# A one-core transformer stack of 18 streamed weight phases: attention by pairs of heads, sums of squares from one folded block, third PSUM pairs, and another order on VectorE

## The chip, the cores and the metric

The kernel runs on one core of one Trainium2 chip. The metric is the time of one execution on the device, in microseconds (us). The kernel before takes 1295.09 us, the median of three runs (1294.28 to 1296.41).

The engines are named as in the profile: PE is TensorE (matmuls, with its weight loads listed apart as PEld), DVE is VectorE, ACT is ScalarE, POOL is GpSimd and SP is SyncE, which only issues DMAs here.

## The reference

The sequence has 256 tokens, the model 1024 columns, everything in fp32. Cut to the order of the work:

```python
def first_block(x, ...):
    x = x + 0.5 * swiglu(rms_norm(x, ffn1_norm), ffn1_w_gate, ffn1_w_up, ffn1_w_down)    # gu0, down0 (2752 wide)
    h = rms_norm(x, mix_norm)
    u = h @ w_in                                                                         # w_in (and the k tiles of gqa)
    f_out = fourier_mixer(u[..., :512], fnet_w, fnet_b)
    a_out = gqa_attention(u[..., 512:1024], u[..., 1024:1152], u[..., 1152:], q_norm, k_norm)   # 8 q heads of 64, 2 kv heads
    x = x + jnp.concatenate([f_out, a_out], axis=-1) @ w_out                             # w_out
    x = x + 0.5 * swiglu(rms_norm(x, ffn2_norm), ...)                                    # gu1, down1
    return rms_norm(x, final_norm)

def second_block(x, mem, positions, ...):
    # layer 0
    x = x + short_conv_mixer(rms_norm_2(x, ...), conv_w_in, conv_w, conv_w_out)          # conv_in, conv_out
    x = x + mem_cross_attention(rms_norm_2(x, ...), rms_norm_2(mem, ...), ...)           # mem0 (4 heads of 256), mem_o0
    x = x + swiglu_2(rms_norm_2(x, ...), ...)                                            # gu2, down2 (2816 wide)
    k_blk, v_blk, k_mean = shared_kv(x, ...)
    # layer 1
    x = x + moba_attention(rms_norm_2(x, ...), ...)                                      # moba (8 heads of 128, causal), moba_o
    x = x + mem_cross_attention(...)                                                     # mem1, mem_o1
    x = x + swiglu_2(...)                                                                # gu3, down3
    return rms_norm_2(x, norm_final)
```

With 256 tokens there is one key block, so `moba_attention` comes down to causal attention over the 256 tokens.

## The kernel before

**Tiles and phases.** Activations lie transposed in SBUF: `x` as 8 blocks of 128 columns by 256 tokens. The weights come once from HBM as 1 MB tiles (8 blocks k of 128 rows by 256 columns) in the order of the table `STREAM`; the comments above name the phases. A tile goes through rings of three: SP loads it into `raw`, ACT rounds it (L772, "hi"), DVE makes what the rounding left (L1057, the "split", "lo"). Activations, too, are kept as a rounded half and a rest. PE then multiplies in two parts: with hi, 512 columns at a time against both halves of the activations (L400), then with lo, 256 columns against the rounded half (L404, L430). Tiles whose outputs must lie with tokens on partitions (values, `value_tile`) use L448, L451 and L454. At the full clock a tile of 16 + 16 matmuls takes PE some 5.6 us.

**Order.** Nothing is scheduled at run time: each engine's program is written out, and semaphores join them. `after(t)` says where ACT rounds tile t+3 and DVE splits tile t+2. `PAIRS` gives each output tile one of the PSUM bank pairs A, B, C (and DD); `OUT` and `EMPTIED` turn that into counts which PE waits for before it writes the pair again. In the attentions, `PIECES` says which k blocks of which later tile PE does while a unit's softmax runs on ACT and DVE: list 0 ahead of the transposes of the probabilities (L637), list 1 between these and the values (L655). `AHEAD` tiles are done before the first unit.

**Attention.** A unit is a head: scores (L616), maxima on DVE, exponentials on ACT (L885), normalising on DVE (L1276), transposes on PE, a copy of the transposed probabilities on ACT ("turned copy"), values on PE, rounding on ACT (L923) and the rest on DVE (L1283). The grouped attention's eight q heads have 64 dimensions each, two to a 128-row block; their scores are issued for two heads together, the rest of the work for one head at a time, and a unit's value matmuls compute 128 columns of which 64 are kept.

**Norms.** The normalised activations are `xn`: x times a gain, rounded by ACT (L811), with the rest by DVE (L1066). The token's factor is applied later, to a product. For it ACT squares x into `work` (L815), POOL folds blocks 2–3 and 4–5 onto 0–1 (L392), PE sums over partitions and the blocks 0, 1, 6, 7 by one-column matmuls (L487, `sums`), DVE takes the inverse root and writes a diagonal, and PE spreads this over all partitions (L495, `spread_diagonal`). The sums stand in the next phase's tile 1, the spread in its tile 2 (`norm`).

**Residuals.** `stream` is DVE's program beside w_out, conv_out, mem_o0, moba_o and mem_o1: for each of four tiles two adds to x (L1071, L1072), the rest of the pair before, then a split.

## Time and profile before

| | |
|---|---|
| runs | 1295.09 us median, 1294.28 to 1296.41 |
| the profiled execution | 1296.04 us, span 1294.0 us |
| PE busy in the span | 1268.7 us (98%), 7566 instructions |
| DVE, ACT, POOL busy | 912.4 us (71%), 659.2 us (51%), 65.4 us (5%) |
| HBM | 219.52 MB read, 170 GB/s over the span |

The span runs from the first to the last instruction on the core; 2.0 us of the profiled execution lie around it. PE's busy share is nearly full, so a change pays in two ways: PE has less to execute, or one of its few waits goes. A row of the timeline has the start, the duration, the engine and line, the operation, what it writes and reads, its size and count, and in brackets how long the engine was idle before it and which instruction's end let it go. A row's duration for several matmuls overlaps the next row by some 0.1 us; the start of the next row is the better end.

### The profile page before, as it was taken

The page shows a single profiled execution, that of the slowest core. Times are in us where ns is not written, and L with a number is a line of the kernel's source. Part 1 is how long each engine was busy: PE and PEld are TensorE (multiplying, and loading weights), DVE is VectorE, ACT ScalarE, POOL GpSimd, SP SyncE. Part 2 cuts the span into 40 slices and gives each one's busy share as a digit, 9 for nine tenths or more (in the row PEclk, how much of TensorE's full clock was granted, in tenths as well). Part 3 has the DMA queues.
Part 4 walks back from the last instruction along what each step waited for, and adds up shares of the span by engine and source line. Part 5 has one row for each costly group of instructions (what it writes and reads, how often), then busy time and mean ns, then how long its engine had stood idle before and what let it go on. Part 6 is the DMA issues. An engine that isn't in the chain of part 4 may idle for free.

```text
span 1294.0 us, 18331 instructions
## 1 busy us (share of the span) xinstructions
PE 1268.7 (98%) x7566; PEld 1123.5 (87%) x7566; DVE 912.4 (71%) x1280; ACT 659.2 (51%) x868; POOL 65.4 (5%) x41
## 2 busy tenths in 40 slices
PE   8999999999999999999999999999989999999997
PEld 7888889878888887888888888889988888888886
DVE  6777856677777855897558777669867647777843
ACT  6655543365555543545446555544545445555532
POOL 1000000001000000431001000010001001000000
PEclk9999999999999999999999999999999999999998
DMA  8565653224455662455336455644435434555550
GB/s 309 176 215 190 228 195 129 68 98 171 162 191 192 217 206 101 173 183 195 130 130 229 170 189 195 223 169 141 153 113 181 167 126 163 182 184 189 197 192 33
DMA packets 51299, 221.75 MB, mean 171 GB/s; under 512 B 4337, under 2 KB 5649, under 8 KB 30737
## 3 DMA queue, kind: packets, MB, share of 16 engines
q1 hardware_dynamic: 50496, 219.47, 48.9%
q8 instruction: 60, 0.98, 0.3%
q10 hardware_dynamic: 720, 1.12, 0.3%
q14 instruction: 23, 0.18, 0.0%
HBM read 219.52 MB, written 1.05 MB: 170 GB/s over the span
## 4 chain that ended last, share of the span: by engine, by line
PE 84%; DVE 12%; ACT 2%; issue 1%; POOL 1%; DMA 1%; SPq 0%; DVEq 0%; ACTq 0%
PE bank L400 45%; PE bank L430 19%; PE bank L404 7%; DVE wt L1057 4%; PE bank L421 3%; PE bank L451 2%; PE bank L487 2%; PE bank L655 2%; PE bank L454 1%; PE bank L616 1%; PE bank L448 1%; DVE scratch L1276 1%; ACT scratch L885 1%; DMA raw<-weights 1%; DVE scratch L1141 0%
## 5 line engine op out<-in xcount | busy, mean ns | idle before, releaser
L1057 DVE TENSOR_TENSOR wt<-raw,wt 128x2048 fp32r<-128x2048 f32 x202 | 462.5, 2293 | 70.1 <-ACT wt L772 69.7
L772 ACT ACTIVATE wt<-raw 128x2048 fp32r<-128x2048 f32 x202 | 386.0, 1911 | 129.6 <-PE bank L404 106.1
L400 PE MATMUL bank<-xn,wt 128*128 128x512 f32 x1712 | 418.1, 394 | 4.8 <-DVE xn L1066 4.3
L400 PEld LDWEIGHTS bank<-xn,wt 128*128 128x128 f32 x1712 | 314.4, 189 | 67.3 <-DVE xn L1066 6.8
L400 PE MATMUL bank<-h,wt 128*128 128x512 f32 (+1 forms) x1024 | 254.1, 395 | 2.2 <-DVE h L1470 1.1
L430 PEld LDWEIGHTS bank<-xn,wt 128*128 128x128 f32 x1856 | 239.2, 191 | 9.4
L430 PE MATMUL bank<-xn,wt 128*128 128x256 f32 x1856 | 242.7, 283 | 0.0
L400 PEld LDWEIGHTS bank<-h,wt 128*128 128x128 f32 (+1 forms) x1024 | 186.0, 188 | 41.9 <-issue 3.6
L1141 DVE TENSOR_TENSOR scratch<-bank,rest 128x512 f32<-128x512 f32 x98 | 67.7, 691 | 92.3 <-ACT rest L784 91.9
L848 ACT ACTIVATE h<-scratch 128x256 fp32r<-128x256 f32 x88 | 36.8, 419 | 154.5 <-DVE scratch L1172 154.5
L784 ACT ACTIVATE rest<-bank 128x512 f32<-128x512 f32 x114 | 67.7, 594 | 87.2 <-PE bank L430 86.9
L404 PEld LDWEIGHTS bank<-h,wt 128*128 128x128 f32 (+1 forms) x704 | 92.2, 191 | 7.9 <-issue 2.6
L404 PE MATMUL bank<-h,wt 128*128 128x256 f32 (+1 forms) x704 | 96.8, 285 | 0.0
L392 POOL TENSOR_TENSOR work<-work 128x512 f32<-128x512 f32 x18 | 38.9, 2164 | 790.8 <-ACT work L815 790.5
L1071 DVE SCALAR_TENSOR_TENSOR x<-bank,x 128x512 f32<-128x512 f32 (+1 forms) x40 | 25.4, 635 | 53.4 <-PE bank L404 31.5
L1153 DVE TENSOR_TENSOR scratch<-scratch,r_x 128x512 f32<-128x512 f32 x86 | 59.9, 697 | 2.9
L811 ACT ACTIVATE xn<-x,vec 128x256 fp32r<-128x256 f32 x64 | 29.0, 500 | 57.0 <-DVE x L1072 57.0
L430 PEld LDWEIGHTS bank<-h,wt 128*128 128x128 f32 x384 | 50.8, 191 | 2.7
L430 PE MATMUL bank<-h,wt 128*128 128x256 f32 x384 | 51.8, 282 | 0.0
L1283 DVE TENSOR_TENSOR h<-bank,h 64x256 fp32r<-64x256 f32 (+2 forms) x24 | 12.3, 512 | 42.5 <-ACT h L923 42.4
L1172 DVE TENSOR_TENSOR scratch<-scratch 128x256 f32<-128x256 f32 x88 | 36.9, 419 | 4.7 <-ACT scratch L846 4.7
L846 ACT ACTIVATE scratch<-scratch 128x256 f32<-128x256 f32 x88 | 35.7, 406 | 5.5 <-DVE scratch L1153 5.3
(176 smaller groups left out, 1037.3 us busy)
## 6 DMA issues: line engine op xcount, KB each, us to landing
raw<-weights SPq DMA_DIRECT2D x158, 1024.0 KB, 4.9
raw<-weights SPq DMA_DIRECT2D x92, 512.0 KB, 5.2
k_t<-mem_t SPq DMA_DIRECT2D x2, 1024.0 KB, 7.7
raw<-weights SPq DMA_DIRECT2D x4, 256.0 KB, 6.9
x<-x_t ACTq DMA_DIRECT2D x4, 256.0 KB, 6.9
out_t<-work SPq DMA_DIRECT2D x4, 256.0 KB, 2.3
v_s<-fourier SPq DMA_DIRECT2D x2, 256.0 KB, 5.2
con<-consts SPq DMA_DIRECT2D x1, 385.5 KB, 9.8
```

Source lines behind the costliest of these rows:

```text
L392: pool.tensor_tensor(work[:, 0:2, :], work[:, 0:2, :], work[:, pair(b), :], ALU.add).then_inc(folded, 1)
L400: return pe.matmul(out, hi, a.rearrange("p a s -> p (a s)"), start=first, stop=False, skip_group_check=True)
L404: return pe.matmul(out[:, S:2 * S], lo, a[:, 0, :], start=False, stop=last, skip_group_check=True)
L421: pe.matmul(out[:, m, 0:S], w[:, 0, m * KB + k, :], a[:, k, i, :], start=k == i == 0, stop=False, skip_group_check=True)
L430: mm = pe.matmul(home, w[:, 1, m * KB + k, :], a[:, k, 0, :], start=False, stop=k == KB - 1, skip_group_check=True)
L772: act.activation(wt[t % RING][:, 0], raw[t % RING][:], ACT.Copy).then_inc(weight_hi, 1)
L784: act.activation(rest_s[i % 3][:], src, ACT.Copy).then_inc(rest_copied, 1)
L848: act.activation(h[0:rows, j, 0, :], gate, ACT.Copy).then_inc(h_rounded, 1)
L1057: dve.tensor_tensor(wt[t % RING][:, 1], raw[t % RING][:], wt[t % RING][:, 0].bitcast(F32), ALU.subtract).then_inc(weight_lo, 1)
L1141: e = dve.tensor_tensor(dst, pair_banks(name, j)[:, :, 0:S], rest_s[i % 3][:], ALU.add)
L1153: dve.tensor_tensor(dst, dst, both(r), ALU.mult).then_inc(drained, 1)
L1172: dve.tensor_tensor(gate, gate, up, ALU.mult).then_inc(whole, 1)
```

## The change

- **Sums of squares.** POOL folds all eight blocks onto one: three adds of 128x512 and one of 128x256 for each of nine norms. `sums` has then one block, two matmuls for eight. They stand at block 5 of tile 1, no longer at block 1.
- **Grouped attention by pairs.** The values of the two heads of a block are two sets of 64-row outputs in one bank, ACT rounds and DVE takes the rest once for 128 rows, and `PIECES` is cut anew. ACT does the exponentials of the next pair before the second turned copy. DVE does maxima and normalising of the first two heads ahead of tile 0's products (before: these products first).
- **Bank pairs.** Tile 2 of w_out, mem_o0, moba_o and mem_o1 writes pair C. A gate or up tile frees its pair at DVE's first add, and in gu1 to gu3 that add of tile 0 stands ahead of the inverse root.
- **`stream`.** Split, then the rest of the same pair; so the third rest stands ahead of the fourth add.
- **Convolution.** The two spreads stand at tiles 2 and 3, block 1 (before: tiles 1 and 2, block 5), and DVE adds tile 0 before it waits for the first. conv_out does blocks 0 to 5 of its tiles 0 and 1 first, then 6 and 7 of both.
- **Moba's value tiles.** With hi both halves of the activations are multiplied, and only what uses lo waits for the split (before: the rounded activations with hi and lo first, so the whole tile waited).
- **Memory attentions.** A tile's `after` stands straight behind the tile's part; mem1 begins with its value tile 0.
- **Others.** The exponential's table is loaded by a small activation after down0, before mem0 and after down2. The loads of x go out on SP's queue between the quarters of the first tile. ACT's squares of `mem` are spread over four tiles of gu0.

```diff
 PAIRS = [
...
-    ("w_in", [B, C, A, B, A]), ("gqa", [A, B, A, B]), ("w_out", [A, B, A, B]),
+    ("w_in", [B, C, A, B, A]), ("gqa", [A, B, A, B]), ("w_out", [A, B, C, A]),
...
-    "gqa": {0: ([(1, 0, 4)], [(1, 4, 6)]), 1: ([], [(1, 6, 8), (2, 0, 2)]), ...
+    "gqa": {0: ([(1, 0, 4)], [(1, 4, 7)], [(1, 7, 8), (2, 0, 2)]), 1: ([], [(2, 2, 6)], [(2, 6, 8), (3, 0, 1)]),
+            2: ([], [(3, 1, 5)], [(3, 5, 8)]), 3: ([], [(O0, 0, 4)], [(O0, 4, 6), (O1, 0, 2)], [(O0, 6, 7), (O1, 2, 7)])},
...
             for i, name in enumerate(FOLDED):
-                for b in (1, 2):
+                for b in range(1, KP):
                     pool.wait_ge(squared, KP * SUM[name] + b + 1)
...
                     pool.tensor_tensor(work[:, 0:2, :], work[:, 0:2, :], work[:, pair(b), :], ALU.add).then_inc(folded, 1)
+                pool.wait_ge(folded, KP * i + KP - 1)
+                pool.tensor_tensor(work[:, 0, :], work[:, 0, :], work[:, 1, :], ALU.add).then_inc(folded, 1)
...
-                blocks = [0, 1, 6, 7] if name in FOLD else list(range(KB))
+                blocks = [0] if name in FOLD else list(range(KB))
...
-                    return {1: {1: lambda: sums(name)}}
-                return {1: {1: lambda: sums(name)}, 2: {1: lambda: spread_factor(name)}}
+                    return {1: {5: lambda: sums(name)}}
+                return {1: {5: lambda: sums(name)}, 2: {1: lambda: spread_factor(name)}}
...
+            def narrow_values(t, out, a, w, beside, ks):
+                if ks[0] == 0:
+                    pe.wait_ge(weight_hi, t + 1)
...
+                            pe.matmul(o[n], a[:, k, i, tok[n]], w[:, 0, :, k, :], start=k == i == 0, stop=False, skip_group_check=True)
+                if ks[0] == 0:
+                    pe.wait_ge(weight_lo, t + 1)
...
+            def grouped_attention(ready):
...
+                for p in range(4):
+                    pieces("gqa", p, 0, ready)
+                    turn(2 * p)
+                    if p < 3:
+                        scores(p + 1)
+                    pieces("gqa", p, 1, ready)
+                    turn(2 * p + 1)
+                    pieces("gqa", p, 2, ready)
+                    pe.wait_ge(a_turned_copied, 2 * p + 2)
...
+                            mm = pe.matmul(acc[3][rows, 0, :], v_s[:, kt, rows], probs_t[i][:, kt, :],
...
-                            beside={1: {5: lambda: spread_factor("mix0")}, 2: {5: lambda: spread_diagonal(DIAG["mix0 first"], 0)}}.get(j, {}))
+                            beside={2: {1: lambda: spread_factor("mix0")}, 3: {1: lambda: spread_diagonal(DIAG["mix0 first"], 0)}}.get(j, {}))
...
-            residual("conv_out", lambda k: [(y_split, k // 2 + 1)])
+            for ks in ((0, 6), (6, KB)):
+                for b in range(2):
+                    residual("conv_out", lambda k: [(y_split, k // 2 + 1)], b, b + 1, ks)
+            residual("conv_out", None, 2)
...
+                for p in range(4):                          # grouped_attention, ScalarE
+                    turned(2 * p)
+                    if p < 3:
+                        exponentials(2 * p + 2)
+                    turned(2 * p + 1)
+                    if p < 3:
+                        exponentials(2 * p + 3)
...
             def stream(write, gain, name):                  # VectorE
-                for b in range(KP + 1):
-                    if b < KP:
...
-                        add_pair(write, b, 1.0)
-                    if b:
-                        rest_pair(name, b - 1, x, gain, xn)
+                for b in range(KP):
...
+                    add_pair(write, b, 1.0)
                     if b < KP - 1:
                         after(FIRST[write] + b)
+                    rest_pair(name, b, x, gain, xn)
...
+                maxima(0)                                   # grouped_attention, VectorE
+                maxima(1)
+                normalise(0)
+                normalise(1)
+                part("gqa", 0)
...
                 if n:                                       # gate_up, VectorE
                     after(t0)
-                factors(name, col_x)
-                after(t0 + 1)
-                spread_to(name, r_x)
+                    whole_of(phase, 0, gu_s[0], taken)
+                    factors(name, col_x)
+                    after(t0 + 1)
+                    spread_to(name, r_x)
+                    factored(0)
...
-                        if i == 0 or j != ended(kind, n, i)[-1]:
+                        if kind != "moba" or i == 0 or j != ended(kind, n, i)[-1]:
                             after(FIRST[kind] + j)
```

On PE, in the grouped attention's first pair of heads, before: transposes of head 0, scores of heads 2 and 3, then values and transposes in turn (L400 and L430 are tile pieces, L637 transposes, L616 scores, L655 values).

```order
151 L637 MATMUL bank<-con,scratch 128x128 x4
152 L616 MATMUL bank<-q_t 128x256 x4
153 L400 MATMUL bank<-mn,wt 128x512 x4
154 L430 MATMUL bank<-mn,wt 128x256 x4
155 L655 MATMUL bank<-scratch,v_s 128x256 x2
156 L637 MATMUL bank<-con,scratch 128x128 x4
157 L400 MATMUL bank<-mn,wt 128x512 x4
158 L430 MATMUL bank<-mn,wt 128x256 x4
159 L400 MATMUL bank<-mn,wt 128x512 x4
160 L430 MATMUL bank<-mn,wt 128x256 x4
161 L655 MATMUL bank<-scratch,v_s 128x256 x2
```

The same stretch of PE after (L405 and L435 are the tile pieces, L639 the transposes, L630 the scores, L658 the values).

```order
151 L639 MATMUL bank<-con,scratch 128x128 x4
152 L630 MATMUL bank<-q_t 128x256 x4
153 L405 MATMUL bank<-mn,wt 128x512 x6
154 L435 MATMUL bank<-mn,wt 128x256 x6
155 L639 MATMUL bank<-con,scratch 128x128 x4
156 L405 MATMUL bank<-mn,wt 128x512 x2
157 L435 MATMUL bank<-mn,wt 128x256 x2
158 L405 MATMUL bank<-mn,wt 128x512 x4
159 L435 MATMUL bank<-mn,wt 128x256 x4
160 L658 MATMUL bank<-scratch,v_s 64x256 x4
161 L639 MATMUL bank<-con,scratch 128x128 x4
```

The two groups of values became one of four 64-row matmuls, behind both transposes; no tile piece stands any longer between a value group and the transposes of the next pair (rows 160, 161).

On DVE, in the second half of `stream` for w_out and the start of gu1, before (L1071 and L1072 add, L1066 takes the rest, L1057 splits a tile, L1121 begins the inverse root).

```order
284 L1071 SCALAR_TENSOR_TENSOR x<-bank,x 128x512
285 L1072 SCALAR_TENSOR_TENSOR x<-bank,x 128x512
286 L1066 SCALAR_TENSOR_TENSOR xn<-x,vec,xn 128x256 x2
287 L1057 TENSOR_TENSOR wt<-raw,wt 128x2048
288 L1071 SCALAR_TENSOR_TENSOR x<-bank,x 128x512
289 L1072 SCALAR_TENSOR_TENSOR x<-bank,x 128x512
290 L1066 SCALAR_TENSOR_TENSOR xn<-x,vec,xn 128x256 x4
291 L1057 TENSOR_TENSOR wt<-raw,wt 128x2048 x2
292 L1121 TENSOR_SCALAR root<-bank 128x2
```

The same stretch of DVE after (L1160 and L1161 add, L1155 takes the rest, L1146 splits, L1228 is tile 0's first add of gu1, L1208 begins the inverse root).

```order
282 L1160 SCALAR_TENSOR_TENSOR x<-bank,x 128x512
283 L1161 SCALAR_TENSOR_TENSOR x<-bank,x 128x512
284 L1146 TENSOR_TENSOR wt<-raw,wt 128x2048
285 L1155 SCALAR_TENSOR_TENSOR xn<-x,vec,xn 128x256 x2
286 L1160 SCALAR_TENSOR_TENSOR x<-bank,x 128x512
287 L1161 SCALAR_TENSOR_TENSOR x<-bank,x 128x512
288 L1155 SCALAR_TENSOR_TENSOR xn<-x,vec,xn 128x256 x2
289 L1146 TENSOR_TENSOR wt<-raw,wt 128x2048 x2
290 L1228 TENSOR_TENSOR scratch<-bank,rest 128x512
291 L1208 TENSOR_SCALAR root<-bank 128x2
```

The third rest moved from behind the fourth add to ahead of it, and one add of gu1 came in ahead of the inverse root.

## Rows read from the trace of the kernel before

**Rows 1.** The page's first part: busy time, share of the span, instructions.
```profile
PE 1268.7 (98%) x7566; PEld 1123.5 (87%) x7566; DVE 912.4 (71%) x1280; ACT 659.2 (51%) x868; POOL 65.4 (5%) x41
```

**Rows 2.** The chain of waits by engine, share of the span.
```profile
PE 84%; DVE 12%; ACT 2%; issue 1%; POOL 1%; DMA 1%; SPq 0%; DVEq 0%; ACTq 0%
```

**Rows 3.** PE's waits, summed: line, releaser, us in total, times, longest.
```profile
PE bank L400 <- DVE xn L1066: 4.3, 5, 2.5
...
PE bank L451 <- DVE wt L1057: 1.7, 2, 1.2
```

**Rows 4.** Instruction groups by form, PE: a count of one-column matmuls.
```profile
L487 PE MATMUL bank<-weigh,work 128*128 128x1 f32 x176 | 20.4, 245 | 0.2 <-ACT work L872 0.2
```

**Rows 5.** Timeline of PE at gu2's sum (start, us, what).
```profile
609.21 1.84 PE L487 MATMUL bank<-weigh,work 128*128 128x1 f32 x16
610.92 2.30 PE L400 MATMUL bank<-xn,wt 128*128 128x512 f32 x9
```

**Rows 6.** Timeline of POOL: folding beside w_out, and an add elsewhere.
```profile
310.88 2.60 POOL L392 TENSOR_TENSOR work<-work 128x512 f32<-128x512 f32 x1 [1.72 <-ACT work L815]
871.57 1.29 POOL L392 TENSOR_TENSOR work<-work 128x512 f32<-128x512 f32 x1 [11.45 <-ACT work L815]
```

**Rows 7.** Timeline of DVE beside w_out.
```profile
310.05 2.28 DVE L1057 TENSOR_TENSOR wt<-raw,wt 128x2048 fp32r<-128x2048 f32 x1
312.99 0.69 DVE L1071 SCALAR_TENSOR_TENSOR x<-bank,x 128x512 f32<-128x512 f32 x1 [0.66 <-PE bank L430]
315.38 0.88 DVE L1066 SCALAR_TENSOR_TENSOR xn<-x,vec,xn 128x256 fp32r<-128x256 f32 x2 [0.19 <-ACT xn L811]
```

**Rows 8.** Timeline of PE: column halves, the grouped attention, w_out, start of gu1.
```profile
229.73 2.46 PE L686 MATMUL bank<-con,root 128*64 128x128 f32 x40
...
254.04 1.13 PE L616 MATMUL bank<-q_t 64*128 64x256 f32 x8
...
259.33 0.66 PE L637 MATMUL bank<-con,scratch 128*128 128x128 f32 x4 [1.15 <-DVE scratch L1276]
...
262.48 1.03 PE L655 MATMUL bank<-scratch,v_s 128*128 128x256 f32 x4
263.35 0.60 PE L637 MATMUL bank<-con,scratch 128*128 128x128 f32 x4
...
291.33 1.10 PE L655 MATMUL bank<-scratch,v_s 128*128 128x256 f32 x4 [1.34 <-DVE h L1283]
...
301.55 3.92 PE L400 MATMUL bank<-h,wt 128*128 128x512 f32 x16 [0.81 <-DVE x L1072]
...
315.25 1.20 PE L400 MATMUL bank<-xn,wt 128*128 128x512 f32 x4 [0.46 <-DVE xn L1066]
```

**Rows 9.** Timeline of the convolution: DVE's split of tile 5, PE.
```profile
535.88 2.29 DVE L1057 TENSOR_TENSOR wt<-raw,wt 128x2048 fp32r<-128x2048 f32 x1
538.59 1.60 PE L430 MATMUL bank<-xn,wt 128*128 128x256 f32 x12
579.39 1.20 PE L400 MATMUL bank<-h,wt 128*128 128x512 f32 x4 [1.14 <-DVE h L1470]
```

**Rows 10.** Timeline of PE and DVE at moba's last value tiles.
```profile
941.57 4.24 PE L448 MATMUL bank<-wt,xn 128*128 128x256 f32 x24 [2.40 <-DVE wt L1057]
946.41 0.68 DVE L1246 TENSOR_TENSOR q_t<-q_t,work 32x512 f32<-32x512 f32 x1
948.43 0.82 PE L616 MATMUL bank<-k_t,q_t 128*128 128x128 f32 x4
952.15 2.63 PE L448 MATMUL bank<-wt,xn 128*128 128x256 f32 x20 [1.47 <-DVE wt L1057]
```

**Rows 11.** Stretches: busy PE, PEld, DVE, ACT, POOL; granted clock; DMA share, GB/s.
```profile
885.00:903.00 18.00, 18.00 (x152) 18.00 (x152) 17.34 (x31) 6.96 (x7) 0.00 (x0) 1.00 0.34 117
...
943.20:946.50 3.30, 3.30 (x18) 3.30 (x17) 2.08 (x5) 1.11 (x4) 0.00 (x0) 0.50 0.68 278
951.00:954.20 3.20, 2.05 (x17) 2.08 (x18) 2.19 (x6) 0.90 (x4) 0.00 (x0) 1.00 0.37 79
```

More of the change, by code:

```diff
@@ L61 @@
     ("gu0", [A, B, C] * 7 + [A]), ("down0", [B, C, DD, A]),
-    ("w_in", [B, C, A, B, A]), ("gqa", [A, B, A, B]), ("w_out", [A, B, A, B]),
-    ("gu1", [A, C, B] * 7 + [A]), ("down1", [C, B, DD, A]),
-    ("conv_in", [C, B, A] * 4), ("conv_out", [C, B, A, C]),
-    ("mem0", [B, A, C, B] + [A, B] * 2), ("mem_o0", [A, B, A, B]),
+    ("w_in", [B, C, A, B, A]), ("gqa", [A, B, A, B]), ("w_out", [A, B, C, A]),
+    ("gu1", [B, C, A] * 7 + [B]), ("down1", [C, A, DD, B]),
+    ("conv_in", [C, A, B] * 4), ("conv_out", [C, A, B, C]),
+    ("mem0", [A, B, C, A] + [B, A] * 2), ("mem_o0", [B, A, C, B]),
     ("gu2", [A, C, B] * 7 + [A]), ("down2", [C, B, DD, A]),
-    ("moba", [B, A, C, B, A] + [B, A] * 4 + [B]), ("moba_o", [A, B, A, B]),
-    ("mem1", [A, C, B] + [A, B] * 3 + [A]), ("mem_o1", [B, A, B, A]),
+    ("moba", [B, A, C, B, A] + [B, A] * 4 + [B]), ("moba_o", [A, B, C, A]),
+    ("mem1", [B, C, A, B] + [A, B] * 3), ("mem_o1", [A, B, C, A]),
     ("gu3", [B, C, A] * 7 + [B]), ("down3", [C, A, DD, B]),
@@ new lines, in scores @@
+                def scores(n):
+                    u, a = u0 + n, units[n]
+                    pe.wait_ge(a_exp, u - 1)
+                    if "qk_tile" in a:
+                        out_of(pe, kind, a["qk_tile"])
+                    if kind == "moba":
+                        pe.wait_ge(head_turned, ROPES.index(("q", n // 2)) + 1)
+                    for t in range(NT):
+                        keys = (t + 1) * P if a["causal"] else S
+                        for i in range(len(a["q"])):
+                            mm = pe.matmul(acc[u % 2][:, t, 0:keys], a["q"][i][:, t * P:(t + 1) * P],
+                                           a["k"][i][:, 0:keys], start=i == 0, stop=i == len(a["q"]) - 1)
+                    mm.then_inc(a_scores, 1)
@@ L761, in _ @@
             act.dma_start(vec[:], vectors).then_inc(vec_landed, 16)
-            for b in range(KP):
-                act.dma_start(x[:, pair(b), :], x_t[:, pair(b), :]).then_inc(x_landed[b], 16)
             act.wait_ge(ones_set, 2)
@@ L1406, in _ @@
             group_rest(3)
-            part("gqa", 0)
-            attention("gqa")
+            grouped_attention()
             stream("w_out", "ffn2_norm", "ffn2")
@@ L1438, in _ @@
             after(FIRST["conv_in"])
+            whole_of("conv_in", 0, conv_s[0], drained)
             dve.wait_ge(spread, DIAG["mix0"])
```

267 lines of the change are left out of this document (172 added, 95 removed).

## The prediction

> **What bounds the kernel now.** First the busy times: PE works 98% of the span, DVE 71%, ACT 51%, POOL 5% [rows 1], and the chain that ended last runs through PE for 84% of the span and through DVE for 12% [rows 2]. So the time is PE's instructions, and beside them a few stretches in which DVE sets the pace. Then PE's waits: the view gives one line each by releaser; those that the change can touch are waits for a rest of the normalised activations, 4.3 us in five, of which 2.5 us are the start, and for splits of value tiles in the memory attentions, 1.7 us in two [rows 3]. All of PE's waits come to under 26 us (1294.0 less 1268.7), so a change of that size must also take away instructions. Then the timeline at the places of the edits, and last the granted clock by stretches.
>
> **The sums of squares (largest term).** Sixteen one-column records of one sum take 1.71 us, from 609.21 to 610.92 [rows 5], 0.107 us each. There are 176 in all, eleven sums [rows 4]; nine of them go from 16 records to 4, which saves 12 x 0.107 = 1.28 us a sum. They stand in PE's own queue, so this is on the path where PE sets the pace. It does at eight of the nine. At the ninth (mix1, ahead of moba) PE is followed by a stretch in which DVE is busy 17.34 of 18.00 us [rows 11]; there the gain waits at DVE and I count none. Sum: 8 x 1.28 = **10.2 us** (all nine: 11.5).
>
> What the saving costs is on POOL: a third add and one of half the size behind the last squares. An add takes 1.29 us alone and 2.60 us beside w_out [rows 6]. The cover is that the sum now stands four blocks later in tile 1 (8 matmuls at 0.24 us, by 16 in 3.92 us [rows 8]: 1.9 us). At gu1 the last square can come at about 316 us (ACT's rounding that releases DVE at 315.38 [rows 7], then a square; an estimate), the folds end at 316 + 1.3 + 0.7 = 318 to 316 + 2.6 + 1.3 = 319.9. PE is at tile 1, block 5 at about 320. So it just fits, and I count nothing; if that cover is gone, a wait up to some 1.3 us at each of the five norms behind a `stream` (below).
>
> The two adds that ran beside w_out show why they can be long: that at 310.88 lasts to 313.48, 1.15 us beyond the end of DVE's split (310.05 + 2.28 = 312.33), which is about the 1.29 us of an undisturbed add counted from there [rows 6, 7]. So the add stood still while DVE held two SBUF operands. The Trainium skill (SBUF — State Buffer, section "Who interferes with whom") says the same in general: a VectorE instruction with two SBUF inputs and a GpSimd instruction that reads SBUF exclude each other, and the loser blocks fully. The trace agrees for POOL as the loser; that DVE's splits could lose to POOL no row here shows. It speaks against this change, since nine longer chains of adds now meet splits.
>
> **Grouped attention.** Values before: two groups a pair of heads, each 0.87 us from 262.48 to 263.35, 1.74 us [rows 8]. After: eight records of half the columns for the pair. The nearest row is that of the scores, which use half of the array in the other direction: eight records, 1.13 us with some 0.1 us that overlaps the next row, 1.03 us; 1.74 − 1.03 = 0.7 us, four times 2.8 us. The bounds: no overlap of the two halves, 0; and the 40 half-wide records at 229.73, 0.06 us each [rows 8] (eight: 0.5 us), four times 1.25 = 5.0 us. [...]
>
> Waits: 1.15 us ahead of the first transposes at 259.33 (for DVE's normalised probabilities) goes, since DVE now does the first two heads' maxima and normalising ahead of tile 0's products; 1.34 us ahead of values at 291.33 (for a rest) [rows 8] goes, since one rest serves two heads and the values stand further behind it: 2.5 us. New: ACT does a head's exponentials before the second turned copy, and the values wait for that copy; some 0.3 us at each of four pairs is my estimate, 1.3 us, since only six to eight blocks cover it. Sum 2.8 + 2.5 − 1.3 = **4.0 us**, from −1 (no overlap, and ACT's two exponentials of about 1 us ahead of each copy all uncovered) to 7.5.
>
> **Bank pairs and `stream`.** At w_out PE waits 0.81 us for a pair at 301.55 and 0.46 us for the third rest at 315.25 [rows 8]. Both go: tile 2 has a fresh pair, and the third rest follows the split that ends at 312.33. Late next: the fourth rest. It ends at 315.38 + 0.88 = 316.26, and moves back by 0.2 us, since the fourth add now stands behind the third rest (313.2 against 312.99) [rows 7]. PE would come to it 1.27 us earlier. This leaves somewhere from 0.5 to 1.27; I take 0.9. At mem_o0, moba_o and mem_o1 the waits for rests share 4.3 − 2.5 − 0.46 = 1.3 us [rows 3]; 0.5 each with what the pair gives. Sum **2.4 us** (1 to 3.5). The pair that gu frees at the add costs and gives nothing: no wait for it in the rows.
>
> **Convolution.** conv_out's wait of 1.14 us at 579.39 goes mostly (PE does blocks 0 to 5 of the next tile first): 1.0. conv_in pays: the spreads come a tile less four blocks, 5.6 − 1.9 = 3.7 us, later, and DVE's loop stands behind them. The lo of tile 5 is ready at 538.17 and wanted at 538.59 [rows 9], 0.4 us to spare. DVE's gaps take part of the 3.7; the cost is 0 to 3.3, and I take 1.2, nearer to the end at which DVE's many small idle times absorb it. Sum **−0.2 us**.
>
> **Moba's value tiles.** Waits of 2.40 us at 941.57 and 1.47 us at 952.15 for splits [rows 10]. With hi first PE has two thirds of the tile's work before it needs the split, so both go: 3.87 us. But the scores behind the first need the turned q, which DVE finishes at 946.41 + 0.68 = 947.09; before they began at 948.43 [rows 10]. So 1.3 us are gained there at once, and the rest only in part, because DVE's next split, too, comes earlier. I take **2.45 us**, from 1.3 to 3.9. The clock: at 943.2 to 946.5, behind the 2.40 us wait, it was granted at 0.50 (1.2 GHz) [rows 11], a loss of half of 3.3 us = 1.65. I leave it in: the wait that replaces it, for q, is about as long.
>
> **Memory attentions.** The splits now stand ahead of the next unit's rest, so the two waits of 1.7 us [rows 3] go; with what mem1's new first tile gives, **2.0 us** (1 to 2.8).
>
> **Start and the rest.** PE begins behind a wait of 2.5 us for the first rest [rows 3]. With x on SP's queue, behind a quarter of weights each, the first x could land a few tenths earlier or later: **0.4 us**, from −0.5 to 1. The early table load and the spread squares of `mem` are on ACT, busy 51% [rows 1]: 0.
>
> **The sum.** 10.2 + 4.0 + 2.4 − 0.2 + 2.45 + 2.0 + 0.4 = 21.25 us. The profiled execution took 1296.04 us (span 1294.0); 1296.04 − 21.25 = **1274.8 us**. It lies 0.95 us above the median of the runs shown; against that median it would be 1273.8.
>
> **The rivals.**
> (1) POOL's chain becomes the bound of the norms. For: adds of 2.60 us next to splits, and 1.9 us of chain more behind the last square. Against: the sum stands 1.9 us later. If late by the 1.3 us at five norms: 1274.8 + 6.5 = 1281.3 us. Chance 0.15.
> (2) ACT's order in the grouped attention turns the gain into waits for turned copies. For: two exponentials of a head stand ahead of the copy. Against: ACT is half idle. The 4.0 are lost: 1278.8 us. Chance 0.10.
> (3) DVE bites nowhere: column halves by the shortest row (+2.2), conv_in's loop takes the delay (+1.2), moba gains its 3.87 and the clock its 1.65 (+3.1): 1274.8 − 6.5 = 1268.3 us. Chance 0.13.
> (4) Slower: the clock. If each new, differently placed short wait of PE were followed by a stretch at 0.50, as that of 2.40 us was, each would cost 1.65 us. From 15 such places on, 24.8 us, the gain is eaten: 1274.8 + 24.8 = 1299.6 us. Against: the wait of 1.47 us at 952.15 left the clock at 1.00 [rows 10, 11], and the edits take away more waits than they add. Chance 0.02.
>
> **Chances and range.** My forecast has 0.60; its own range is 1270 to 1280, from the bounds of the two largest terms. The whole range, with (1) to (3) inside: 1267 to 1284. About 0.2% (2.6 us) is what a measurement can tell from no change: faster by more 0.96 (forecast and (1) to (3), less a little for several of their losses together), within it 0.02, slower by more 0.02.
>
> **What would show it.** Right: sums of four records under 0.5 us with no wait in front of them; eight value records in about 1.0 us; no wait at w_out's third tile, and at gu1's third rest; scores that wait for q near moba's end; a split that PE waits for around conv_in's tile 5. Wrong: waits of sums for POOL, or of spreads for DVE's diagonals, at the beginning of each gate-up phase; values that wait over 0.5 us for turned copies; stretches at 0.50 that were not there before.

## The result, and the profile after

The changed kernel takes 1287.9 us (median of four runs, 1286.05 to 1289.97) against 1294.69 us before, a ratio of 0.9932 with a 95% interval of 0.9917 to 0.9946. The forecast was 1274.8 us in a range of 1267 to 1284. It is faster, as forecast, but by 6.8 us where 21 were expected: the time lies outside the range. (The two medians by themselves give 0.9948; the ratio given stands for 8.8 us. Beside the kernels below the one before took 1295.71 to 1297.49 us, so differences of 2 us between times that were not taken together say little.) The profiled execution took 1286.05 us, span 1284.3 us; it is the fastest of the four.

The first part of the page, then the chain by engine (they answer to [rows 1] and [rows 2]):

```profile
PE 1253.6 (98%) x7458; PEld 1104.9 (86%) x7458; DVE 930.5 (72%) x1276; ACT 657.3 (51%) x867; POOL 90.4 (7%) x59
...
PE 77%; DVE 17%; issue 2%; ACT 1%; POOL 1%; DMA 1%; SPq 0%; DVEq 0%; ACTq 0%; POOLq 0%
```

PE lost 108 instructions, as worked out, and 15.1 us of busy time, near the 14.3 of the forecast's terms for the sums (11.5) and the values (2.8). But DVE is busy for 18 us more with four instructions fewer, and its share of the chain went from 12% to 17%. Two groups of DVE's instructions show where; the columns are the group and its count, then busy time in all and mean ns of one, then idle time before. First before:

```profile
L1057 DVE TENSOR_TENSOR wt<-raw,wt 128x2048 fp32r<-128x2048 f32 x202 | 462.5, 2293 | 70.1 <-ACT wt L772 69.7
L1066 DVE SCALAR_TENSOR_TENSOR xn<-x,vec,xn 128x256 fp32r<-128x256 f32 x64 | 30.4, 518 | 1.4 <-ACT xn L811 1.1
```

and after:

```profile
L1146 DVE TENSOR_TENSOR wt<-raw,wt 128x2048 fp32r<-128x2048 f32 x202 | 471.8, 2338 | 68.7 <-ACT wt L823 68.4
L1155 DVE SCALAR_TENSOR_TENSOR xn<-x,vec,xn 128x256 fp32r<-128x256 f32 x64 | 42.0, 697 | 7.7 <-ACT xn L862 7.6
```

The same 202 splits take 9.3 us more, the same 64 halves of rests 11.6 us more. PE's waits, summed, first one of before that [rows 3] does not have, then after:

```profile
PE bank L421 <- DVE xn L1066: 0.3, 1, 0.3
...
PE bank L405 <- DVE xn L1155: 7.5, 10, 1.5
PE bank L518 <- DVE diag L1203: 6.4, 4, 2.9
PE bank L677 <- DVE q_t L1349: 2.8, 1, 2.8
PE bank L435 <- DVE wt L1146: 2.1, 2, 1.2
PE bank L474 <- DVE wt L1146: 1.0, 1, 1.0
PE bank L426 <- DVE xn L1155: 1.0, 2, 0.7
```

Waits for rests were to go; they grew from 4.6 us in six to 8.5 in twelve ([rows 3] and here; the start has 2.5 and 2.7 of them). Three new waits for the diagonal came, 3.5 us in all; the fourth, of 2.9 us, is the last norm's and was there before (L495). Beside w_out the timeline of the changed kernel (DVE, POOL and PE in one order of time) shows one such place; it answers to [rows 6 to 8]:

```profile
298.20 2.28 DVE L1146 TENSOR_TENSOR wt<-raw,wt 128x2048 fp32r<-128x2048 f32 x1
299.83 1.82 POOL L395 TENSOR_TENSOR work<-work 128x512 f32<-128x512 f32 x1 [95.00 <-ACT work L866]
300.40 1.93 DVE L1155 SCALAR_TENSOR_TENSOR xn<-x,vec,xn 128x256 fp32r<-128x256 f32 x2
...
305.20 1.79 POOL L395 TENSOR_TENSOR work<-work 128x512 f32<-128x512 f32 x1 [3.55 <-ACT work L866]
305.77 1.90 DVE L1155 SCALAR_TENSOR_TENSOR xn<-x,vec,xn 128x256 fp32r<-128x256 f32 x2
307.72 1.21 PE L405 MATMUL bank<-xn,wt 128*128 128x512 f32 x4 [1.54 <-DVE xn L1155]
...
310.53 1.47 POOL L395 TENSOR_TENSOR work<-work 128x512 f32<-128x512 f32 x1 [3.54 <-ACT work L866]
310.77 6.13 DVE L1146 TENSOR_TENSOR wt<-raw,wt 128x2048 fp32r<-128x2048 f32 x2
310.91 1.19 PE L405 MATMUL bank<-xn,wt 128*128 128x512 f32 x4 [0.55 <-DVE xn L1155]
312.08 2.67 POOL L397 TENSOR_TENSOR work<-work 128x256 f32<-128x256 f32 x1
314.90 0.58 PE L510 MATMUL bank<-weigh,work 128*128 128x1 f32 x4
...
320.51 0.71 PE L518 MATMUL bank<-diag,ones 128*128 128x128 f32 x4 [1.15 <-DVE diag L1203]
```

POOL's add at 299.83 stands still until the split ends at 300.48 and goes through at once then, to 301.65; the rest that is due at 300.40 takes 1.93 us instead of 0.88. The same at 305.77, and PE waits 1.54 us for that rest. At 310.77 an add holds the split, then another holds the next: 6.13 us instead of 4.49, and the inverse root stands behind them. The sum itself is on time, by little (the last fold ends at 314.75, the sum starts at 314.90), and short.

How far the changed kernel is ahead of the one before, read at the start of the same instruction in both traces, gives the balance by stage. It is worked out from starts such as 300.08 before and 292.55 after for DVE's first add at w_out (7.53 us ahead).

| stretch | ahead at its end, us | gained in it | forecast for it |
|---|---|---|---|
| start, gu0 | 0.26 | 0.26 | 1.7 (x0's sum, start) |
| down0 (the sum of mem) | 1.60 | 1.34 | 1.3 |
| w_in, Fourier mixer (the sum of mix) | 2.49 | 0.89 | 1.3 |
| grouped attention to w_out's first add | 7.53 | 5.04 | 4.0 |
| w_out and the start of gu1 | 6.32 | −1.21 | 2.2 |
| conv_in, conv_out, to mem0's first value tile | 4.13 | −2.19 | −0.2 |
| mem0 to mem_o0's first add | 7.46 | 3.33 | 2.3 |
| mem_o0 and the start of gu2 | 6.24 | −1.22 | 1.8 |
| down2 to moba's unit 1 | 5.47 | −0.77 | 0 |
| moba | 7.74 | 2.27 | 2.45 |
| moba_o (the lead stays at 7.74) and mem1, to mem_o1's first add | 10.89 | 3.15 | 2.8 |
| mem_o1 and the start of gu3 | 9.72 | −1.17 | 1.8 |

(The forecasts are the terms of the prediction with 1.28 us for the sum that falls into a stretch; moba_o's 0.5 us are in mem1's row, and so is half of the memory attentions' 2.0.)

The table adds up to 9.7 us, not to 6.8, because the two profiled executions lie 10.0 us apart (1296.04 and 1286.05). Part of that is the clock: the one before has two stretches granted 0.50 (1.2 GHz) that the one after has not, at 8.0 to 11.3 us in the start and at 943.2 to 946.5 in moba [rows 11].

### The profile page after: what moved, and what is told of

The parts are those of the page before. It is cut to its first block, busy times and chain, and to the rows that moved or that the text cites. A ratio compares the mean times of both kernels' runs of the same rounds, so it can differ in the third digit from the quotient of the medians.

```text
span 1284.3 us, 18137 instructions
## 1 busy us (share of the span) xinstructions
PE 1253.6 (98%) x7458; PEld 1104.9 (86%) x7458; DVE 930.5 (72%) x1276; ACT 657.3 (51%) x867; POOL 90.4 (7%) x59
## 4 chain that ended last, share of the span: by engine, by line
PE 77%; DVE 17%; issue 2%; ACT 1%; POOL 1%; DMA 1%; SPq 0%; DVEq 0%; ACTq 0%; POOLq 0%
PE bank L405 42%; PE bank L435 16%; PE bank L409 7%; DVE wt L1146 6%; PE bank L474 2%; PE bank L426 2%; DVE xn L1155 2%; PE bank L705 1%; PE bank L477 1%; PE bank L677 1%; DMA raw<-weights 1%; DVE x L1161 1%; DVE x L1160 1%; PE bank L510 1%; DVE scratch L1228 1%
## 5 line engine op out<-in xcount | busy, mean ns | idle before, releaser
L1146 DVE TENSOR_TENSOR wt<-raw,wt 128x2048 fp32r<-128x2048 f32 x202 | 471.8, 2338 | 68.7 <-ACT wt L823 68.4
L405 PE MATMUL bank<-xn,wt 128*128 128x512 f32 x1712 | 417.8, 394 | 8.1 <-DVE xn L1155 7.5
L405 PEld LDWEIGHTS bank<-xn,wt 128*128 128x128 f32 x1712 | 313.9, 189 | 71.4 <-DVE xn L1155 10.5
L405 PE MATMUL bank<-h,wt 128*128 128x512 f32 (+1 forms) x1024 | 253.6, 394 | 0.0
L435 PEld LDWEIGHTS bank<-xn,wt 128*128 128x128 f32 x1856 | 238.6, 191 | 10.9 <-DVE wt L1146 1.6
L435 PE MATMUL bank<-xn,wt 128*128 128x256 f32 x1856 | 242.4, 283 | 1.2 <-DVE wt L1146 1.2
L405 PEld LDWEIGHTS bank<-h,wt 128*128 128x128 f32 (+1 forms) x1024 | 185.9, 188 | 39.0 <-issue 4.0
L1228 DVE TENSOR_TENSOR scratch<-bank,rest 128x512 f32<-128x512 f32 x98 | 67.6, 690 | 90.1 <-ACT rest L835 89.8
L395 POOL TENSOR_TENSOR work<-work 128x512 f32<-128x512 f32 x27 | 44.5, 1647 | 769.1 <-ACT work L866 768.8
L1160 DVE SCALAR_TENSOR_TENSOR x<-bank,x 128x512 f32<-128x512 f32 (+1 forms) x40 | 25.3, 633 | 49.2 <-PE bank L409 31.5
L435 PEld LDWEIGHTS bank<-h,wt 128*128 128x128 f32 x384 | 50.8, 191 | 4.0 <-DVE wt L1146 1.3
L435 PE MATMUL bank<-h,wt 128*128 128x256 f32 x384 | 52.1, 283 | 0.9 <-DVE wt L1146 0.9
L1155 DVE SCALAR_TENSOR_TENSOR xn<-x,vec,xn 128x256 fp32r<-128x256 f32 x64 | 42.0, 697 | 7.7 <-ACT xn L862 7.6
```

What stands on the lines that cost most here:

```text
L395: pool.tensor_tensor(work[:, 0:2, :], work[:, 0:2, :], work[:, pair(b), :], ALU.add).then_inc(folded, 1)
L405: return pe.matmul(out, hi, a.rearrange("p a s -> p (a s)"), start=first, stop=False, skip_group_check=True)
L435: mm = pe.matmul(home, w[:, 1, m * KB + k, :], a[:, k, 0, :], start=False, stop=k == KB - 1, skip_group_check=True)
L1146: dve.tensor_tensor(wt[t % RING][:, 1], raw[t % RING][:], wt[t % RING][:, 0].bitcast(F32), ALU.subtract).then_inc(weight_lo, 1)
L1155: e = dve.scalar_tensor_tensor(dst[:, k, 1, :], src[:, k, :], v(gain, k), dst[:, k, 0, :].bitcast(F32), ALU.mult, ALU.subtract)
L1160: link(dve.scalar_tensor_tensor(home, out[:, :, S:2 * S], scale, home, ALU.mult, ALU.add))
```

## The experiments

Two theories. **P**: POOL's adds and DVE's instructions with two SBUF operands shut each other out, and the change makes an add start just when such an instruction of DVE is due. **O**: the new order itself costs (the sum four blocks later, tile 0's add ahead of the inverse root, the fourth add behind the third rest), and POOL only follows. Each kernel below starts from the changed one; ratios are to the kernel before, with the 95% interval.

### Without folds

```diff
-                for b in range(1, KP):
-                    ...                                  # POOL's four adds of a norm
-                pool.tensor_tensor(work[:, 0, :], work[:, 0, :], work[:, 1, :], ALU.add).then_inc(folded, 1)
-                    pe.wait_ge(folded, KP * (FOLD[name] + 1))
+                    pe.wait_ge(squared, KP * SUM[name] + KP)
```

> The changed kernel with POOL's folding adds left out (the sums then cover block 0 of eight only; that part of the computation is missing). Theory P (POOL's adds and DVE's instructions with two SBUF operands shut each other out; the new order lets an add start exactly when a rest is due): the rests beside w_out take 0.88 us again (1.93 and 1.90 in the changed kernel), the two splits at the start of gu1 4.5 us (6.13), PE's waits of 1.54, 0.55 and 1.15 us at w_out, mem_o0 and mem_o1 shrink to some 0.5 in all at each; about 2.7 us at each of the three places, 0.8 at conv_out and mem0's first tile, 0.7 at the first sum: 8 to 10 us faster than the changed kernel, about 1278 us. Theory O (the order itself: the sum four blocks later, tile 0's add ahead of the inverse root, a fourth add behind the third rest): the rests get shorter but PE's waits stay within 0.5 us of what they are; under 2.5 us faster, 1285 to 1288 us.

Measured: 1273.2 us, ratio 0.982 (0.9804 to 0.9835): 14.7 us faster than the changed kernel (14.5 by the ratios). Of the 13.1 us between the two profiled executions 11.6 are waits of PE that went. Its rests and splits, then the same place beside w_out:

```profile
L1139 DVE TENSOR_TENSOR wt<-raw,wt 128x2048 fp32r<-128x2048 f32 x202 | 462.3, 2292 | 71.0 <-ACT wt L816 70.7
...
L1148 DVE SCALAR_TENSOR_TENSOR xn<-x,vec,xn 128x256 fp32r<-128x256 f32 x64 | 28.0, 479 | 8.0 <-ACT xn L855 7.8
```

```profile
303.97 0.88 DVE L1148 SCALAR_TENSOR_TENSOR xn<-x,vec,xn 128x256 fp32r<-128x256 f32 x2
307.94 4.49 DVE L1139 TENSOR_TENSOR wt<-raw,wt 128x2048 fp32r<-128x2048 f32 x2
308.08 1.20 PE L398 MATMUL bank<-xn,wt 128*128 128x512 f32 x4 [0.31 <-DVE xn L1148]
```

The order is that of the changed kernel, and only 0.31 us of its 3.24 us of waits at this place are left. O is out. P holds, but I had undersized it: 8 to 10 us were expected.

### DVE's order beside the residual tiles put back

```diff
-                for b in range(KP):
...
+                for b in range(KP + 1):
...
+                    if b:
+                        rest_pair(name, b - 1, x, gain, xn)
                     if b < KP - 1:
                         after(FIRST[write] + b)
-                    rest_pair(name, b, x, gain, xn)
```

> The changed kernel with only DVE's order beside the residual tiles put back (add, rest of the pair before, split). Theory P: the add of POOL that is released by a split's end meets an add from PSUM and holds nothing up; rests 0.88 us again, POOL's adds 2.6 us again; the waits of 1.54 us become about 0.46 and those of 0.55 go to 0; the wait of 1.15 us for the diagonal stays, since the last two adds still meet the two splits. 1.6 us at each of three places, 0.5 to 1 at conv_out: 4 to 6 us faster, about 1282 us. Theory O: the third rest is late again as before the change and the pairs' gain alone shows; 0 to 1.5 us faster, 1286 to 1288 us.

Measured: 1278.98 us, ratio 0.987 (0.9849 to 0.9891), 8.9 us faster than the changed kernel (8.0 by the ratios), more than the 4 to 6 expected. POOL adds as much as there, but beside the adds from PSUM:

```profile
304.20 2.28 DVE L1146 TENSOR_TENSOR wt<-raw,wt 128x2048 fp32r<-128x2048 f32 x1
305.04 2.61 POOL L395 TENSOR_TENSOR work<-work 128x512 f32<-128x512 f32 x1 [1.71 <-ACT work L866]
306.40 0.68 DVE L1160 SCALAR_TENSOR_TENSOR x<-bank,x 128x512 f32<-128x512 f32 x1
308.65 1.21 PE L405 MATMUL bank<-xn,wt 128*128 128x512 f32 x4 [0.79 <-DVE xn L1155]
```

The add waits for the split and then runs from 306.40 on; DVE's add of 0.68 us, which reads PSUM and one SBUF operand, isn't held up. The new order, meant as a gain, was the costliest part of the change as long as POOL's adds run free. The wait for the diagonal, which I had expected to stay, fell from 1.15 us to 0.1; that DVE comes to the two splits earlier is the likely reason, not one tested by itself.

### The convolution put back

```diff
-                            beside={2: {1: ...spread_factor("mix0")}, 3: {1: ...spread_diagonal(...)}}
+                            beside={1: {5: ...spread_factor("mix0")}, 2: {5: ...spread_diagonal(...)}}
-            for ks in ((0, 6), (6, KB)):
-                for b in range(2):
-                    residual("conv_out", lambda k: [(y_split, k // 2 + 1)], b, b + 1, ks)
-            residual("conv_out", None, 2)
+            residual("conv_out", lambda k: [(y_split, k // 2 + 1)])
```

> The changed kernel with the convolution's two spreads back at tiles 1 and 2, block 5, and conv_out's tiles in plain order. My reading of the trace: PE's waits of 1.19 us for tile 5's split and 0.87 us for the split of conv_out's tile 1 go, one of about 1.1 us at conv_out's blocks 6 and 7 comes back: 1.0 to 2.0 us faster, 1286 us. The rival, that the spreads' place is nothing and the delay comes from POOL's longer chain: within 0.4 us of the changed kernel at the end of conv_in.

Measured: 1287.28 us, ratio 0.9927 (0.991 to 0.9944), 0.6 us faster than the changed kernel, which the runs cannot tell from nothing. In the traces the stretch from the end of down1 to mem_o0's first add gains 2.7 us (3.84 us against the kernel before, where the changed one gains 1.14), the waits at conv_in's tile 5 and conv_out's tile 1 are gone, and the one for conv_out's block 6 is back (0.89 us). Of the 2.7 us 2.4 were lost again in this execution where it ran at half clock and the changed kernel's did not (granted 0.50 at 221.8 to 225.2 and at 942.0 to 945.4): 1.5 before w_out and 0.9 in moba. So the conv part of the change is a loss by the trace; by this run's time alone that isn't shown.

### The sums put back

```diff
-                for b in range(1, KP):
+                for b in (1, 2):
...
-                pool.tensor_tensor(work[:, 0, :], work[:, 0, :], work[:, 1, :], ALU.add).then_inc(folded, 1)
...
-                blocks = [0] if name in FOLD else list(range(KB))
+                blocks = [0, 1, 6, 7] if name in FOLD else list(range(KB))
...
-                    return {1: {5: lambda: sums(name)}}
+                    return {1: {1: lambda: sums(name)}}
```

> The changed kernel with the sums as before: two adds on POOL, sums over four blocks by 16 records, at block 1 of tile 1. Theory P: PE has 9 x 1.28 = 11.5 us more to do; the two rests beside each residual phase stay at 1.9 us (two adds still meet them), but the splits at the start of the gate-up phases take 2.28 us again and the waits of 1.15 us for the diagonal shrink, so 11.5 - 3 x 1.5 - 1 = 6 us slower than the changed kernel, about 1294 us. Theory O: the sum's later place was the trouble, so the waits for rests go, too: 3 us slower at most, 1290 us.

Measured: 1291.28 us, ratio 0.9957 (0.9941 to 0.9974), 3.4 us slower than the changed kernel, with intervals that just overlap: less than P's 6, and near O's bound of 3. What tells them apart is in the trace: two adds still meet two rests, and the waits for rests stay with the old place of the sum.

```profile
307.57 1.79 POOL L395 TENSOR_TENSOR work<-work 128x512 f32<-128x512 f32 x1 [3.55 <-ACT work L864]
308.14 1.90 DVE L1153 SCALAR_TENSOR_TENSOR xn<-x,vec,xn 128x256 fp32r<-128x256 f32 x2
310.09 1.19 PE L403 MATMUL bank<-xn,wt 128*128 128x512 f32 x4 [1.52 <-DVE xn L1153]
...
313.13 4.49 DVE L1144 TENSOR_TENSOR wt<-raw,wt 128x2048 fp32r<-128x2048 f32 x2
```

The splits at 313.13 take 4.49 us again, without the last two adds beside them. With them go the three waits of 1.15 us for the diagonal. In the profiled executions PE is busy 11.2 us more than in the changed kernel and waits 6.0 us less. So of the 11.5 us that the shorter sums take from PE, some 3.4 are left in the changed kernel.

### Both put back, and the third rest moved up

Both of DVE's order and the convolution put back:

> The changed kernel with DVE's order beside the residual tiles and the convolution's order both put back. Theory P and the stage readings: the 8 us of the stream order alone and the 2.7 us that the convolution's order costs up to the end of mem0 add up: 1276 us, and about 3 us over the kernel without folds. The rival, that the two are one delay (DVE late beside conv_out) and don't add: 1279 us, as with the stream order alone.

Measured: 1278.06 us, ratio 0.9862 (0.9848 to 0.9875). Between the ends of down1 and mem0 its trace gains 2.8 us on the kernel before, the stream order alone 2.2, and the changed kernel 1.1. So of the 2.7 us that the convolution's order gave by itself only 0.5 come on top, as the rival has it. But this execution ran at half clock (0.50) at 504.2 to 507.6, too, right after a first such stretch; the other two have only the first, and up to conv_in's third product it falls 1.1 us behind the kernel with the convolution alone put back. With that allowed for, some 1.6 of the 2.7 come on top: a part is one delay, DVE being late beside conv_out, and how large a part this run leaves open. The medians, 0.9 us apart with overlapping intervals, say no more.

From there, the third rest directly behind the second (the edit to `stream`, against the changed kernel):

```diff
                     add_pair(write, b, 1.0)
+                    if b in (1, 2):
+                        rest_pair(name, b - 1, x, gain, xn)
+                    if b in (2, 3):
+                        rest_pair(name, b, x, gain, xn)
                     if b < KP - 1:
                         after(FIRST[write] + b)
-                    rest_pair(name, b, x, gain, xn)
```

> As the kernel with both put back, but the third rest directly behind the second, ahead of the third split: it stands ahead of the fourth add as in the changed kernel, but no rest stands behind a split. Theory P: POOL's adds still follow a split's end and meet adds from PSUM, so the rests stay at 0.88 us, and PE's waits of 0.46 to 0.79 us for the third rest at w_out, mem_o0 and mem_o1 go: 1.0 to 1.7 us faster than the kernel with both put back, about 1274.5 us. The rival: DVE's wait for ACT's rounding ahead of the third rest (some 0.3 us) and the later split cost as much: within 0.5 us of it.

Measured: 1287.23 us, ratio 0.9931 (0.9919 to 0.9943): a miss, 9 us slower than the kernel that it starts from. (In the traces it is 10.7 us: 7.7 from w_out's first add on, 3.0 ahead of that, nearly all at half clock.) Its rests are short, as I said, but the split now starts just after POOL's add:

```profile
307.08 1.48 POOL L395 TENSOR_TENSOR work<-work 128x512 f32<-128x512 f32 x1 [1.71 <-ACT work L863]
307.32 3.39 DVE L1143 TENSOR_TENSOR wt<-raw,wt 128x2048 fp32r<-128x2048 f32 x1
310.63 0.68 DVE L1157 SCALAR_TENSOR_TENSOR x<-bank,x 128x512 f32<-128x512 f32 x1
313.95 1.21 PE L405 MATMUL bank<-xn,wt 128*128 128x512 f32 x4 [1.50 <-DVE xn L1152]
```

The split takes 3.39 us, the fourth add and the fourth rest stand behind it, and PE waits 1.50 us. I had looked only at what follows a split's end; whoever starts first holds the other, at either end.

### Moba's value tiles put back

```diff
-                if narrow:
-                    narrow_values(t, out, a, w, beside, ks)
-                    return
...
+                            for i in range(2):
+                                pe.matmul(o[n][:, 0], a[:, k, 0, tok[n]], w[:, i, :, k, :], ...)
```

> The changed kernel with moba's value tiles as before (the whole tile waits for the split). If the term of 2.45 us is right: the waits of 2.4 and 1.5 us for splits come back, the wait of 2.8 us for q goes, 2 to 3 us slower over moba, and with it the stretch at half clock behind the 2.4 us wait may come back (1.6 us of that). The rival, that DVE sets the time of moba either way: within 1 us of the changed kernel over moba.

Measured: 1288.69 us, ratio 0.9943 (0.9928 to 0.9958). In the trace it loses 0.76 us to the changed kernel over moba; the waits of 2.40 and 1.10 us for splits come back in place of the one of 2.76 us for q:

```profile
939.61 3.11 PE L473 MATMUL bank<-wt,xn 128*128 128x256 f32 x24 [2.40 <-DVE wt L1148]
...
948.69 2.51 PE L473 MATMUL bank<-wt,xn 128*128 128x256 f32 x19 [1.10 <-DVE wt L1148]
```

That is the rival's: DVE and ACT set the time of most of moba either way. The rest of the 2.27 us that the changed kernel gains there against the kernel before is about the half-clock stretch at 943.2 [rows 11], which cost 1.65 us and came in neither of these two executions.

### POOL's adds held back

The rule as now read says when POOL may add for nothing: while DVE adds from PSUM. Nothing is taken away here.

```diff
                     pool.wait_ge(squared, KP * SUM[name] + b + 1)
+                    if name in ("ffn2", "mem0", "ffn0", "mem1", "ffn1") and b < KP - 1:
+                        pool.wait_ge(split_done, KP * OPERAND[name] + b + 1)     # DVE's rest of the pair
```

> The changed kernel with one thing more: beside the residual tiles each of POOL's first two adds waits until DVE's rest of the same pair is done, so that it starts beside DVE's next add, which reads PSUM and one SBUF operand. Nothing is taken away; POOL's work only comes later. Theory P: these adds take 1.3 us, the rests 0.88 again, the waits of 1.54 and 0.55 us for rests nearly go (0.3 left), as without folds; the last two adds still meet the two splits, so the wait of 1.15 us for the diagonal stays or shrinks to 0.6. 1.8 to 2.8 us at each of three places, 1 to 2 at conv_out and mem0: 7 to 9 us faster than the changed kernel, about 1280 us. The rival (POOL's chain is the bound): later adds make later sums, PE waits for the folded block; no faster than 1286 us.

Measured: 1283.02 us (1278.49 to 1284.14), ratio 0.9879 (0.9861 to 0.9898).

```profile
308.82 0.87 DVE L1157 SCALAR_TENSOR_TENSOR xn<-x,vec,xn 128x256 fp32r<-128x256 f32 x2
309.61 0.68 DVE L1162 SCALAR_TENSOR_TENSOR x<-bank,x 128x512 f32<-128x512 f32 x1
309.82 1.28 POOL L397 TENSOR_TENSOR work<-work 128x512 f32<-128x512 f32 x1 [3.07 <-DVE xn L1157]
312.93 1.20 PE L407 MATMUL bank<-xn,wt 128*128 128x512 f32 x4 [0.38 <-DVE xn L1157]
```

Add and rest both have their undisturbed times, in the new order, and PE's wait of 1.54 us for the third rest is gone. From w_out's first add to the end its trace gains 7.1 us on the changed kernel, as P had it. The medians say 4.9, the ratios, each to the kernel before as measured beside it, 6.9. In the profiled execution 3.2 us were lost ahead of w_out, at half clock. The waits for the diagonal stay (1.13 and twice 1.16 us), as P had it, too.

The same with the convolution put back and the spread at block 5 of tile 2:

```diff
-                return {1: {5: lambda: sums(name)}, 2: {1: lambda: spread_factor(name)}}
+                return {1: {5: lambda: sums(name)}, 2: {5: lambda: spread_factor(name)}}
```

> The same, with the convolution's order put back, too, and the spread of the factor at block 5 of tile 2 (block 1 in the changed kernel), so that the delay of the two splits has cover: theory P gives 2 to 3 us from the convolution and 0.6 to 1.1 at each of three gate-up phases: 1275 us. The rival for the last part: a later spread makes DVE's first product late and PE waits for a bank pair; then 1277 us or more.

Measured: 1276.62 us, ratio 0.9839 (0.9826 to 0.9853): 1.6% under the kernel before and by its median the fastest of the complete kernels, though its interval overlaps that of the kernel with both put back. No wait for a gate-up phase's diagonal is left in its trace, and no new one for a bank pair. Against the kernel above each of the three stretches from a residual phase into gate-up gains 1.4 us (0.6 to 1.1 were expected) and the convolution with mem0 1.7 (2 to 3).

## Why the prediction was wrong

- **The step that failed** is in the term of the sums: "So it just fits, and I count nothing; if that cover is gone, a wait up to some 1.3 us". I weighed POOL's longer chain only as a late sum. The sums are on time in the changed kernel (0.7 us in all is waited for POOL, at x0). The price is paid by DVE: beside w_out a rest of 0.88 us takes 1.93, two splits of 4.49 take 6.13, and PE waits 3.2 us there and 2.6 at mem_o0 and at mem_o1. Taking POOL's adds out gives 14.7 us, about the whole gap: 1273.2 us against the forecast of 1274.8. That kernel lacks the adds; the other terms, taken together, come out in it, and the stages where the loss was come out one by one: w_out, mem_o0 and mem_o1 with the gate-up starts gain 2.5, 2.4 and 2.4 us there (forecast 2.2, 1.8 and 1.8), the stretch from conv_in to mem_o0's first add 2.2 (forecast 2.1). Within that last one it is luck: the convolution costs as much in conv_in as in the changed kernel (1.5 us), and mem0 gives more than forecast.
- **Which way the lock falls.** I wrote that no row shows DVE losing to POOL. A row of the kernel before does, in the convolution, and I had not looked for it:

```profile
543.80 1.29 POOL L385 TENSOR_TENSOR scratch<-scratch,r_x 128x512 f32<-128x512 f32 x1 [8.58 <-DVE scratch L1458]
544.24 3.01 DVE L1057 TENSOR_TENSOR wt<-raw,wt 128x2048 fp32r<-128x2048 f32 x1
```

  The split that starts 0.44 us into POOL's add takes 3.01 us, 0.73 more than the others. The Trainium skill (SBUF — State Buffer, section "Who interferes with whom") says that issue order decides who blocks; all runs here agree, with the 1.93 us of a rest behind an add and the 2.61 us of an add behind a split. I cited that section and priced one side of it.
- **Bank pairs and `stream`** (forecast 2.4 us): the waits for pairs went. That "the third rest follows the split that ends at 312.33" was the reason given for a gain; it is what puts the rest against POOL's add. With the sums in them the three stretches were to gain 5.8 us and lost 3.6; without folds the same order leaves 0.31 us of waits at w_out.
- **The sums on PE**: 108 records and 11.7 us less work (one-column matmuls: 20.4 us before, 8.7 after), as forecast; mem's gave 1.34 us against 1.28. At mix1 I had counted nothing; it lost 0.77, again with rests held by POOL (two waits, 1.0 us, against one of 0.3 before; the kernel without folds has none).
- **Grouped attention** (4.0): 5.04 us. The mechanism was right; the value records take 1.02 us a pair (262.37 to 263.39) against my 1.03, and of the 1.3 us of new waits for turned copies 0.23 came, once. (Four times 0.3 is 1.2, and only three of the four pairs have a next pair's exponentials ahead of the copy.) The upper bound was misread: the 40 records at 229.73 move 128 columns each, those of the values 256. At the same rate per column eight of them take 0.98 us (an estimate from 2.46 us for 40), so 1.02 is about the best that this row promises, and neither the bound of 5.0 us nor the +2.2 of rival (3) was there to be had.

```profile
262.37 1.08 PE L658 MATMUL bank<-scratch,v_s 128*64 128x256 f32 x8 [0.23 <-ACT scratch L942]
...
263.39 0.66 PE L639 MATMUL bank<-con,scratch 128*128 128x128 f32 x4
```

- **Convolution** (−0.2): conv_in cost 1.54 us where I said 1.2, 1.19 of it in the wait that I named. conv_out lost 0.65 where it was to gain 1.0: the wait for block 6 went, but with tile 1 taken earlier PE waits 0.87 us for that tile's split, which DVE does behind the last product, and 1.0 us for mem0's first split. Whose split is due next I had not asked there.

```profile
533.44 2.18 PE L435 MATMUL bank<-xn,wt 128*128 128x256 f32 x16 [1.19 <-DVE wt L1146]
...
576.82 1.70 PE L435 MATMUL bank<-h,wt 128*128 128x256 f32 x12 [0.87 <-DVE wt L1146]
```

- **Moba** (2.45): 2.27 us, near in size by luck: most of it is the clock, for which I had counted nothing, and not the waits; putting the old form back costs 0.76.
- **Memory attentions** (2.0, or 2.5 with moba_o's 0.5): 3.9 us without their sums. **Start** (0.4 and x0's 1.28): 0.26; PE waits 0.7 us there for the folded block. The kernel before ran at half clock at 8.0 to 11.3 us in its profiled execution, so at one clock the start gained less than that. No experiment takes x's new queue back by itself; what it costs or gives stays open.
- **The rivals.** The first, POOL's chain, was the nearest, with 0.15; its place was right, its mechanism (late sums) and its price (6.5 us) were not. At 14.7 us in its place the range would have reached 1289.5.

## What to carry to other kernels

An add put on idle POOL is free only where DVE has no instruction with two SBUF operands due; read from the order what DVE issues when such an add is released, and hold the add back (one semaphore here, 5 to 7 us) until DVE works from PSUM. Before "the other engine waits" is priced, look in the trace for both orders of the pair, since a lock costs whichever comes second, and the second may be the engine on the path. And a wait that moves earlier work forward asks for the next tile's split, too: name the next thing due at each place where PE is let go.

## What the runs showed of the hardware

- Which of two instructions starts first decides who pays. A 128x2048 split beside POOL's 128x512 add: 2.28 us if it starts first (the add then takes up to 2.61), 3.39 if it starts 0.24 us later.
- The granted clock is not the same at the same place in every kernel. The stretch near 221 to 228 us, behind a wait of 0.6 to 1.3 us for ACT and twenty two-column matmuls, has 1.00 in the changed kernel and 0.79 and 0.71 in the fastest one; the stretch behind moba's wait for q, 2.7 us in both, 1.00 and 0.62 (means of windows that hold part of a stretch at 0.50). First the changed kernel, then the fastest (PE, PEld, DVE, ACT, POOL busy, then PEclk, DMA share, GB/s):

```profile
221.00:224.30 3.30, 3.30 (x30) 3.30 (x30) 1.97 (x11) 0.00 (x0) 0.00 (x0) 1.00 0.74 293
...
941.80:945.10 3.30, 3.30 (x26) 3.25 (x27) 3.27 (x7) 0.00 (x0) 0.00 (x0) 1.00 0.00 0
```

```profile
221.00:224.30 3.30, 3.30 (x26) 3.30 (x26) 1.06 (x6) 0.00 (x0) 0.00 (x0) 0.79 0.91 318
224.40:227.70 3.30, 3.30 (x22) 3.30 (x22) 1.01 (x6) 0.00 (x0) 0.00 (x0) 0.71 0.06 25
...
937.20:940.50 3.30, 3.30 (x20) 3.30 (x20) 2.16 (x6) 1.03 (x5) 0.00 (x0) 0.62 0.41 84
```

  Each such stretch is worth 1 to 3 us, so kernels that differ by less were compared here by the same stretch of their traces. What decides between the levels at one place these runs leave open. The length of the wait alone does not: of the nine kernels that wait 2.7 to 2.8 us for q, four have a stretch at 0.50 at its end or behind it, and near 221 us one stands behind a wait of 0.55 us (the convolution put back) and none behind one of 0.91 (both put back).
